# Attention of a two-layer encoder: slabs in the order K, Q, V, O, and the second pair's probabilities turned inside O's first half

**Profiler page.** One profiled execution on the slowest core, in us unless ns is written; L12 is line 12 of the kernel. 1 busy time (PEld: TensorE's weight loads), 2 busy tenths in 40 slices (PEclk: granted clock), 3 DMA queues, 4 the chain that ended last, 5 costly groups with the idle time before them and its releaser, 6 DMA issues.

```text
span 664.4 us, 10256 instructions; the slowest of 8 cores (661.6 to 664.4 us)
## 1 busy us (share of the span) xinstructions
PE 642.1 (97%) x4080; PEld 588.6 (89%) x4080; DVE 317.7 (48%) x733; ACT 251.9 (38%) x557; POOL 9.7 (1%) x23
## 2 busy tenths in 40 slices
PE   7999799999999999999999999999999899999995
PEld 6798689898898989899999999999999789999951
DVE  4797867869686865301544444410031722332322
ACT  5575665564747455103522222210053321322221
POOL 0000000000000000000200000000010000000000
PEclk8999999999999999999999999999999999999998
DMA  8753615251544424897476666666636536899940
GB/s 239 267 153 106 163 60 159 95 191 52 170 95 128 126 97 146 284 352 285 138 219 208 197 195 205 202 192 215 195 127 202 179 128 198 269 296 299 290 169 16
DMA packets 37801, 121.42 MB, mean 183 GB/s; under 512 B 4408, under 2 KB 8698, under 8 KB 37754
## 3 DMA queue, kind: packets, MB, share of 16 engines
q1 hardware_dynamic: 33482, 116.49, 55.6%
q10 hardware_dynamic: 4272, 4.28, 2.7%
HBM read 120.43 MB, written 0.33 MB: 182 GB/s over the span
## 4 chain that ended last, share of the span: by engine, by line
PE 90%; DVE 5%; ACT 2%; DMA 1%; issue 1%; SPq 0%; DVEq 0%
PE ps L453 17%; PE ps L595 12%; PE ps L395 12%; PE ps L224 9%; PE ps L218 6%; PE ps L217 6%; PE ps L216 6%; PE ps L604 3%; PE ps L554 2%; PE ps L482 2%; PE ps L404 2%; PE ps L473 2%; PE ps L318 1%; DMA raw<-in_slabs 1%; PE ps L300 1%; PE ps L387 1%
## 5 line engine op out<-in xcount | busy, mean ns | idle before, releaser
L216 PE MATMUL ps<-hs,whi 128*128 128x512 f32 x192 | 78.3, 408 | 0.0
L218 PE MATMUL ps<-hs,wlo 128*128 128x512 f32 x192 | 75.8, 395 | 0.0
L217 PE MATMUL ps<-hs,whi 128*128 128x512 f32 x192 | 75.7, 394 | 0.0
L453 PE MATMUL ps<-hs,more 128*128 128x194 f32 x448 | 74.8, 328 | 0.1
L453 PEld LDWEIGHTS ps<-hs,more 128*128 128x128 f32 x448 | 73.7, 189 | 0.7 <-ACT hs L843 0.6
L1010 DVE SCALAR_TENSOR_TENSOR cacc<-xbc,par,cacc 128x511 f32<-128x511 f32 (+3 forms) x96 | 63.8, 666 | 5.9 <-ACT cacc L713 3.6
L224 PE MATMUL ps<-hw,raw 128*128 128x194 f32 (+1 forms) x384 | 66.2, 328 | 0.0
L224 PEld LDWEIGHTS ps<-hw,raw 128*128 128x128 f32 x384 | 64.1, 189 | 0.6
L595 PE MATMUL ps<-hs,more 128*128 128x128 f32 x448 | 50.8, 275 | 1.5 <-DVE hs L1335 1.5
L595 PEld LDWEIGHTS ps<-hs,more 128*128 128x128 f32 x448 | 50.3, 192 | 1.6 <-issue 1.6
L1193 DVE SCALAR_TENSOR_TENSOR mix<-ps,par,rpost 128x194 f32<-128x194 f32 (+1 forms) x16 | 6.5, 409 | 93.2 <-ACT rpost L652 93.2
(11 more groups left out here) (218 smaller groups left out, 977.3 us busy)
## 6 DMA issues: line engine op xcount, KB each, us to landing
raw<-in_slabs SPq DMA_DIRECT2D x112, 512.0 KB, 5.4
more<-in_slabs SPq DMA_DIRECT2D x104, 512.0 KB, 5.4
csb<-cs_scratch ACTq DMA_DIRECT2D x8, 514.0 KB, 5.2
h<-in_x SPq DMA_DIRECT2D x8, 256.0 KB, 8.9
par<-in_par SPq DMA_DIRECT2D x1, 306.0 KB, 10.5
rows<-in_rows SPq DMA_DIRECT2D x1, 256.0 KB
out<-down SPq DMA_DIRECT2D x2, 128.0 KB, 2.6
wdt<-in_wdt SPq DMA_DIRECT2D x1, 128.0 KB, 4.4
```

The lines of the kernel that those rows point to most:

```text
L216: pe.matmul(ps[:, bank, :], wh, k.hs[:, c, 0, :], start=(c == 0), stop=False)
L217: pe.matmul(ps[:, bank, :], wh, k.hs[:, c, 1, :], start=False, stop=False)
L218: return pe.matmul(ps[:, bank, :], wl, k.hs[:, c, 0, :], start=False, stop=(c == KT - 1))
L453: up = lambda n, c, bank: pe.matmul(ps[:, bank, 0:NU], weights(n, c), k.hs0[:, c, :], start=(c == 0), stop=(c == KT - 1))
```

**Old kernel.**

| | before |
|---|---|
| time, median of 3 runs | 666.77 us |
| profiled execution: its time, its span | 666.1 us, 664.4 us |
| TensorE busy | 642.1 us (97%) |
| VectorE busy | 317.7 us (48%) |
| ScalarE busy | 251.9 us (38%) |
| share of TensorE in the chain that ended last | 90% |
| mean granted TensorE clock of that core | 0.992 |
| attention, from the first K/V matmul to the last of O, in the chain | 494.0 to 550.6 us |

**Computes.**

```python
def rmsnorm(x, w): ...                       # fp32, mean of squares over the channels

# one shared K/V after the first layer, then a layer of attention and an FFN
kv = rmsnorm(h, kv_norm) @ w_kv + b_kv        # (L, 512): K 4 heads x 64, V 4 heads x 64
k, v = jnp.split(kv, 2, axis=-1)
mix = swa_sink_attention(rmsnorm(h, b_norm_pre[j]), w_q[j], b_q[j], sinks[j], w_o[j], b_o[j], k, v)
h = h + rmsnorm(mix, b_norm_post[j])
ffn = conv_ffn(rmsnorm(h, f_norm_pre[i]), f_up[i], f_conv_w[i], f_conv_b[i], f_down[i])
h = h + rmsnorm(ffn, f_norm_post[i])

def swa_sink_attention(h, w_q, b_q, sinks, w_o, b_o, k, v):
    q = (h @ w_q + b_q).reshape(b, nc, CHUNK, N_KV_HEADS, Q_PER_KV, ATT_HEAD_DIM)     # 16 query heads
    kb, vb = chunk_band(k), chunk_band(v)     # own chunk of 64 frames and the one before
    s = jnp.einsum('bcqhgd,bckhd->bchgqk', q, kb) * (ATT_HEAD_DIM ** -0.5)            # masked
    p = jax.nn.softmax(jnp.concatenate([s, sink], axis=-1), axis=-1)[..., :-1]        # learned sink
    o = jnp.einsum('bchgqk,bckhd->bcqhgd', p, vb).reshape(b, L, Q_DIM)
    return o @ w_o + b_o
```

**Change tried.** The slabs come in the order K, Q, V, O. The first four that are worked side by side are K's two and two of the queries, whose scaled input ScalarE now writes in the same loop. V's two slabs stand between the last queries and scores 2; V is turned after scores 2, and scores 3 come after the transposes of the probabilities 0 and 1. Transposes 2 and 3 stand after six column tiles of O's first half, their product with V after the seventh. PSUM banks are dealt out anew, and the filler in front of O goes from 6 matmuls to 2.

```diff
-WARM = (9, 10, 4, 8, 6, 10)
+WARM = (9, 10, 4, 8, 2, 10)
 LATE = 4
-SCORE_BANKS = ((7, 0), (1, 2), (4, 5), (7, 0))
-HALF_BANKS = ((5, 0), (4, 6))
-VALUE_BANKS = ((6, 1), (3, 2))
+Q_ORDER = (0, 4, 1, 2, 3, 5, 6, 7)
+SCORE_BANKS = ((7, 0), (1, 4), (7, 0), (1, 4))
+HALF_BANKS = ((7, 4), (5, 6))
+VALUE_BANKS = ((5, 6), (2, 3))
+MIX_BANKS = (0, 1)
...
     post_squares(1, NV)
     keep_clock(WARM[1], 7, 256).then_inc(k.warmed, 1)
     kv = lambda n, c, bank: pe.matmul(ps[:, bank, 0:NV], weights(n, c), k.hk[:, c, :], start=(c == 0), stop=(c == KT - 1))
-    first_slabs([(KV0 + j, j, kv) for j in range(4)], k.part_done, KT, lambda step: step == KT and pre_squares(1, NV), 1)
-
-    def query_slab(t):
-
-        slab_ready(QS0 + t)
-        for c in range(KT):
-            if t == 0:
-                pe.wait_ge(k.hq_done, c + 1)
-            last = pe.matmul(ps[:, 5 + t // 4, (t % 4) * P:(t % 4 + 1) * P], weights(QS0 + t, c), k.hq[:, c, :],
-                             start=(c == 0), stop=(c == KT - 1))
-        last.then_inc(k.slab_used, 1)
+
+    def query(n, c, bank):
+
+        t = Q_ORDER[n - QS0]
+        if n < QS0 + 2:
+            pe.wait_ge(k.hq_done, c + 1)
+        return pe.matmul(ps[:, 2 + t // 4, (t % 4) * P:(t % 4 + 1) * P], weights(n, c), k.hq[:, c, :],
+                         start=(c == 0), stop=(c == KT - 1))
+
+    first_slabs([(KV0, 0, kv), (KV0 + 1, 1, kv), (QS0, 2, query), (QS0 + 1, 3, query)], k.part_done, KT,
+                lambda step: step == KT and pre_squares(1, NV), 1)
     def scores(u):
...
         pe.wait_ge(k.qz_done, u + 1)
         pe.wait_ge(k.kv_done, kt + 1)
         if u == 1:
-            pe.wait_ge(k.kv_scaled, 3)
-        if u == 2:
+            pe.wait_ge(k.kv_scaled, 2)
+        if u >= 2:
+            pe.wait_ge(k.masked, u - 1)
+        if u == 3:
             pe.wait_ge(k.vtok_done, 1)
-        if u == 3:
-            pe.wait_ge(k.masked, 1)
         for t in range(4):
             last = pe.matmul(ps[0:NQ, SCORE_BANKS[u][t // 2], (t % 2) * NV:(t % 2 + 1) * NV], k.qz[:, kt * 4 + t, h, :], k.kp[:, kt, :],
                              start=True, stop=True)
         last.then_inc(k.scores_ready, 1)
-    for t in range(KT):
-        query_slab(t)
-        if t == 2:
-            pe.wait_ge(k.kv_done, 4)
-            for kt in range(2):
-                pe.transpose(ps[:, 4, kt * P:(kt + 1) * P], k.vp[:, kt, 0:P], k.ident[:, :])
-                last = pe.transpose(ps[0:CH, 4, (2 + kt) * P:(3 + kt) * P], k.vp[:, kt, P:NV], k.ident[:, :])
-            last.then_inc(k.vtok_ready, 1)
-        if t == 5:
-            scores(0)
-            scores(1)
-    scores(2)
-    scores(3)
+    def v_tokens():
+        pe.wait_ge(k.masked, 2)
+        pe.wait_ge(k.kv_done, 4)
+        for kt in range(2):
+            pe.transpose(ps[:, 4, kt * P:(kt + 1) * P], k.vp[:, kt, 0:P], k.ident[:, :])
+            last = pe.transpose(ps[0:CH, 4, (2 + kt) * P:(3 + kt) * P], k.vp[:, kt, P:NV], k.ident[:, :])
+        last.then_inc(k.vtok_ready, 1)
     def values(u):
...
         a, b = VALUE_BANKS[u % 2]
         pe.wait_ge(k.probs_done, u + 1)
         if u == 0:
+            pe.wait_ge(k.kv_scaled, 4)
+        if u == 1:
             pe.wait_ge(k.qz_done, 4)
-            pe.wait_ge(k.masked, 2)
         if u >= 2:
             pe.wait_ge(k.pta_done, u - 1)
             pe.wait_ge(k.ptb_done[0], u - 1)
...
         if h == 0:
             pe.wait_ge(k.masked, 3 + kt)
         r = slice(64 * h, 64 * h + 64)
-        pe.matmul(ps[r, (4, 7)[kt], 0:4 * NQ], k.vtok[:, kt, r], k.pta[u % 2][:, :, :], start=True, stop=False)
-        pe.matmul(ps[r, (4, 7)[kt], 0:4 * NQ], k.vtok[0:CH, 2 + kt, r], k.ptb[u % 2][:, :, :], start=False, stop=True).then_inc(k.o_ready, 1)
-
-    def o_columns(kt):
+        pe.matmul(ps[r, MIX_BANKS[kt], 0:4 * NQ], k.vtok[:, kt, r], k.pta[u % 2][:, :, :], start=True, stop=False)
+        pe.matmul(ps[r, MIX_BANKS[kt], 0:4 * NQ], k.vtok[0:CH, 2 + kt, r], k.ptb[u % 2][:, :, :], start=False, stop=True).then_inc(k.o_ready, 1)
+
+    def o_ready(kt):
         pe.wait_ge(k.o_done, kt + 1)
         if kt == 0:
...
             pe.wait_ge(k.padded, 2)
         for j in range(4):
             slab_ready(O0 + 4 * kt + j)
-        for m in range(KT):
+
+    def o_columns(kt, *ms):
+
+        for m in ms:
             for j in range(4):
                 kk = 4 * kt + j
                 last = pe.matmul(ps[:, HALF_BANKS[kt][m // 4], (m % 4) * P:(m % 4 + 1) * P], weights(O0 + kk, m), k.o2[:, kk, :],
...
             if kt and m == 3:
                 last.then_inc(k.half_ready, 1)
+    for i in range(2, 6):
+        slab(QS0 + i, 2, query)
+    scores(0)
+    scores(1)
+    for i in range(6, KT):
+        slab(QS0 + i, 3, query)
+    for i in range(2):
+        slab(VS0 + i, 5 + i, kv)
+    scores(2)
+    v_tokens()
     values(0)
     values(1)
+    scores(3)
     mix_values(0)
     mix_values(1)
-    keep_clock(WARM[4], 6)
-    o_columns(0)
+    keep_clock(WARM[4], 3)
+    o_ready(0)
+    o_columns(0, 0, 1, 2, 3, 4, 5)
     values(2)
     values(3)
+    o_columns(0, 6)
     mix_values(2)
     mix_values(3)
-    o_columns(1)
+    o_columns(0, 7)
+    o_ready(1)
+    o_columns(1, *range(KT))
     def sum_squares(done, half, bank):
...
         for c in range(KT):
             act.wait_ge(k.h_done, KT * t + c + 1)
             act.activation(dst[:, c, :], k.h[:, c, h0:SEQ], ACT.Copy, scale=col(k, name, off + c)).then_inc(k.part_done, 1)
+            if t:
+                act.activation(k.hq[:, c, :], k.h[:, c, SEQ - P:SEQ], ACT.Copy, scale=col(k, "b_pre", c)).then_inc(k.hq_done, 1)
             act.activation(k.sqs[:, c, 0:width], k.h[:, c, h0:SEQ], ACT.Square).then_inc(k.bsq_done, 1)
         act.wait_ge(k.sq_summed, 2 * t + 2)
         rsqrt(k.rpre[:, 0:width], ps[:, 7, 0:width]).then_inc(k.rstd_done, 1)
...
     mix_squares(1, KV0, NV)
     next_parts(1, "kvn", 0, k.hk, V0, NV)
-    for c in range(KT):
-        act.activation(k.hq[:, c, :], k.h[:, c, SEQ - P:SEQ], ACT.Copy, scale=col(k, "b_pre", c)).then_inc(k.hq_done, 1)
-    for i in range(4):
+
+    def kv_bias(i):
         act.wait_ge(k.kv_scaled, i + 1)
         dst = (k.kp if i < 2 else k.vp)[:, i % 2, :]
         act.activation(dst, k.kvs[i % 2][:, :], ACT.Identity, bias=col(k, "b_kv", i)).then_inc(k.kv_done, 1)
-    act.wait_ge(k.vtok_ready, 1)
-    act.activation(k.vtok[:, 0:2, :], ps[:, 4, 0:2 * P].rearrange("p (k d) -> p k d", k=2), ACT.Copy)
-    act.activation(k.vtok[0:CH, 2:4, :], ps[0:CH, 4, 2 * P:4 * P].rearrange("p (k d) -> p k d", k=2), ACT.Copy).then_inc(k.vtok_done, 1)
-
+
+    def v_tokens():
+        act.wait_ge(k.vtok_ready, 1)
+        act.activation(k.vtok[:, 0:2, :], ps[:, 4, 0:2 * P].rearrange("p (k d) -> p k d", k=2), ACT.Copy)
+        act.activation(k.vtok[0:CH, 2:4, :], ps[0:CH, 4, 2 * P:4 * P].rearrange("p (k d) -> p k d", k=2), ACT.Copy).then_inc(k.vtok_done, 1)
     def exp_scores(u):
         act.wait_ge(k.nmax_done, u + 1)
...
     def o_copy(kt):
         act.wait_ge(k.o_ready, 2 * kt + 2)
-        act.activation(k.o2[:, kt * 4:kt * 4 + 4, 0:NQ], ps[:, (4, 7)[kt], 0:4 * NQ].rearrange("p (i q) -> p i q", i=4), ACT.Copy).then_inc(k.o_done, 1)
-
+        act.activation(k.o2[:, kt * 4:kt * 4 + 4, 0:NQ], ps[:, MIX_BANKS[kt], 0:4 * NQ].rearrange("p (i q) -> p i q", i=4), ACT.Copy).then_inc(k.o_done, 1)
+
+    kv_bias(0)
+    kv_bias(1)
     exp_scores(0)
     exp_scores(1)
+    kv_bias(2)
+    kv_bias(3)
+    v_tokens()
     probs_by_keys(0)
     probs_by_keys(1)
     o_copy(0)
...
     dve.memset(k.qz[:, :, :, :], 0.0).then_inc(k.qz_zeroed, 1)
     boundary(1, "f_post", 0, V0, NV)
     dve.wait_ge(k.rstd_done, 5)
-    for i in range(4):
-        dve.wait_ge(k.slab_used, KV0 + i + 1)
-        if i >= 2:
+
+    def kv_scale(i):
+        if i < 2:
+            dve.wait_ge(k.slab_used, KV0 + i + 1)
+        else:
+            dve.wait_ge(k.slab_used, VS0 + i - 1)
             dve.wait_ge(k.kv_done, i - 1)
-        dve.tensor_tensor(k.kvs[i % 2][:, :], ps[:, i, 0:NV], k.rpre[:, 0:NV], ALU.mult).then_inc(k.kv_scaled, 1)
+        dve.tensor_tensor(k.kvs[i % 2][:, :], ps[:, (0, 1, 5, 6)[i], 0:NV], k.rpre[:, 0:NV], ALU.mult).then_inc(k.kv_scaled, 1)
     def queries(kt):
-        dve.wait_ge(k.slab_used, QS0 + 4 * kt + 4)
+        dve.wait_ge(k.slab_used, QS0 + (5, KT)[kt])
         if kt:
             dve.wait_ge(k.qz_done, 2)
-        own.link(dve.tensor_tensor(k.qs[:, :, :], ps[:, 5 + kt, :].rearrange("p (i q) -> p i q", i=4)[:, :, PAD:P],
+        own.link(dve.tensor_tensor(k.qs[:, :, :], ps[:, 2 + kt, :].rearrange("p (i q) -> p i q", i=4)[:, :, PAD:P],
                                    mid(k.rpre[:, NV - NQ:NV], 4), ALU.mult))
         b = k.par[:, COL["b_q"] + 4 * kt:COL["b_q"] + 4 * kt + 4].rearrange("p (i o) -> p i o", o=1)
         for h in range(2):
...
         return k.par[:, i:i + 4].rearrange("p (i o) -> p i o", o=1).to_broadcast([P, 4, NQ])
     dve.wait_ge(k.qz_zeroed, 1)
+    kv_scale(0)
+    kv_scale(1)
```

(11 more changed lines are left out.)

**Estimate beforehand.** TensorE was taken to bound the kernel, with matrix work unchanged; 3.7 us of waits and filler removed, less small added costs, gave about 3.4 us net: 666.8 - 3.4 = 663.4 us, range 662.4 to 665.0 us.

**After the run.** Run time went down by 0.68%.

| | before | after |
|---|---|---|
| time, median of 10 runs | 666.94 us | 662.0 us |
| profiled execution: its time, its span | 666.1 us, 664.4 us | 661.95 us, 660.1 us |
| shortest span of a core in it | 661.6 us | 657.2 us |
| attention stage, on every core | 72.7 us | 69.1 us |
| start of VectorE's last two operations to the end of the core | 4.5 to 4.8 us | 4.1 us |

The ratio of the times is 0.9932 with a 95% interval of 0.9913 to 0.9950, which is 4.5 us (3.3 to 5.8) off 666.9 us; the two medians differ by 4.9 us. Forecast were 3.4 us and 663.4 us.

The account below looks back on a forecast made before the run.

Parts of the forecast that it names:

- The waits for the queries and for the mask pass: Third scores' wait for queries, 1.0 us, and first mixing matmuls' wait for the mask pass, 1.3 us, were to be removed.
- Filler: In front of O: 4 matmuls fewer, 8 records of 0.112 us, 0.9 us removed; copy of o ends about where O begins.
- Splitting O's first half: In O: the second half's 0.5 us wait for the copy of o was to go, covered by m = 7 of the first.
- the second pair's probabilities would be ready in time: In O: exponentials and normalising take about 5 us, six columns give 5.4 us; later transposes should just find them done.
- The first step: First side-by-side slabs: only their first step was to start late, by 0.3 us, the cost added for TensorE.
- a step to take TensorE 1.1 us and ScalarE 1.02 us: First slabs: TensorE about 1.1 us per step; ScalarE 0.72 us plus 0.30 us for the query copy, just under it.
- The 0.1 us wait for V's copy: At the fourth scores: they may wait 0.1 us for V's copy, an added cost.
- All behind it is TensorE-bound, so the end moves with it: Behind attention: the kernel's end was to move by the net 3.4 us, from 666.8 to 663.4 us.

**Why the prediction was right in direction and cause, and short by 1.1 us.**

The main cause of the measured gain is that TensorE, which bounds the kernel, no longer waits inside attention: the stage from the sums of squares ahead of it to the last FFN fell from 72.7 to 69.1 us on every core of the two profiles, 3.6 of the 4.5 us (3.3 to 5.8) measured. V's two slabs in the place of the waits are worth 2.1 us of it, four filler matmuls fewer 0.8 us, O's first half split 0.6 us. Another 0.6 us came at the very end of the program and was not forecast. Forecast were 3.4 us in all; the interval does not exclude them, and what the forecast lacked is read from the traces.

- The waits for the queries and for the mask pass were forecast to go, 1.0 + 1.3 us: right, both are gone from the trace. With V's slabs put back among the first four in the changed kernel the stage took 71.2 us, so V's place is worth 2.1 us net, and the wait for the queries was back at 1.0 us.
- Filler, forecast 0.9 us for four matmuls fewer: the kernel before with only that changed had a stage shorter by 0.8 us. The missing tenth fits the copy of o (the product of the probabilities with V, copied by ScalarE): in that run O's first matmul began at 529.70 us, 0.06 us after the copy's end, and O's first half took 7.25 us in the chain for 7.15 us.
- Splitting O's first half so that the copy of o is not waited for, forecast 0.5 us: 0.62 us as the only change to the kernel before, and 0.63 us when taken out of the changed one. That the second pair's probabilities would be ready in time was right: in the changed kernel VectorE finished them at 533.87 us, and their transposes followed O's sixth column tile at 534.47 us with no wait, 0.6 us to spare.
- Costs: the first step of the side-by-side slabs was forecast to start 0.3 us late, and a step to take TensorE 1.1 us and ScalarE 1.02 us. The first step began 0.17 us later (5.73 us after the start of the sums, for 5.56 us); a step then took TensorE 1.1 us, and ScalarE had its own done in 0.89 us. At the first scores TensorE was 0.36 us later than the moved work explains: they began 27.45 us after the start of the sums before (515.93 us) and 22.17 us after (510.59 us), 5.28 us sooner, where V's two slabs (5.20 us) and its transposes (0.44 us) had left. The 0.1 us wait for V's copy did not come.
- Net 3.4 us for the stage, measured 3.6 us. The term that was sized too low is what stood behind the queries: between their end and the first matmul of the probabilities with V lay 6.10 us before (522.11 to 528.21), in which TensorE's work was the third and fourth scores (2.60 us) and 16 transposes (0.97 us). That leaves 2.53 us, where the two waits that the forecast took from the waits view sum to 2.3 us. After, the same stretch is 4.04 us (521.97 to 526.01) with V's transposes (0.44 us) in it, so nothing but work is left. The split of O was sized at 0.5 us and gave 0.62 us.
- "All behind it is TensorE-bound, so the end moves with it" is the step that failed. It held for 98.46 us, to VectorE's last two operations, alike in all kernels run wherever the clock was full. But the store of the output then ended 0.6 us sooner: VectorE's program had become one instruction shorter, by a wait that merged with another (955 of its instructions in the trace for 956), and the fetch of instructions that had run among the last stores came behind them. Adding one idle wait to the changed kernel brought the end, from VectorE's last two operations on, back from 4.1 us to 4.5 to 4.9 us; taking one from the kernel before brought it from 4.5 to 4.8 us to 4.1 us. That one instruction was enough is shown both ways in the traces; the ratios of the times, with intervals of 0.2 to 0.3% either way, cannot show it. The Trainium skill, Runtime: NRT & Kernel Launch, section Instruction fetch mechanics, says that each sequencer refills its instruction memory by a DMA queue of its own in blocks of 16 KB, at a cost that is mostly hidden. One of the two queues of instruction fetches here agrees in size (32 fetches, 0.52 MB), the other, to which the last fetch belongs, moved 8 KB at a time (15 fetches, 0.12 MB, in the kernel before); and beside the last stores a fetch was not hidden, it cost 0.6 us.

So of the 1.1 us by which the forecast fell short, 0.2 us lie in the stage and 0.6 us at the end. Of the 4.5 us, 4.2 are accounted for; the interval is too wide to say that anything is missing. One more contribution is possible and not shown. In the order of before the granted clock fell to half 1.0 to 2.0 us after the end of the wait for the mask pass on 9 of 32 cores, all of which had come into the stage at full clock, and this cost 1.5 to 3.2 us each. Six of the nine were in one execution, that of the kernel before with four filler matmuls fewer; two had only O's first half split, and one only a VectorE instruction less. The clock fell on none of the 24 cores of the changed kernel, the one with O's first half whole and the one with an idle VectorE wait. The filler in front of O cannot have set the falls off: they began 40.7 to 41.7 us after the start of the sums and the filler comes at 42.1 us. A time is that of the slowest of eight cores, so such a fall would count in some executions, and the spans leave room for it: over cores with a mean clock over 0.985, those of the changed kernel with an idle VectorE wait average 659.62 us (62 spans) and those of the kernel before, run alongside, 663.58 us (120 spans), 4.0 us apart, where the stage gives 3.6 us and the end nothing. Against it stands that the kernel before itself showed no such fall on its 8 cores, and that with V's slabs put back, and waits of 1.0 and 0.6 us with them, the four cores at full clock showed none either. The Trainium skill, TensorE: Matmul & The Clock Gate, section What's actually happening, describes such a fall as a gate between 2.4 and 1.2 GHz set by how busy TensorE has been. The trace agrees on one core of the kernel before with one VectorE instruction less: no matmul at all from 526 to 527 us, the clock at 0.50 from 529 us. The seven other cores waited as long at a clock that stayed at 1.00.

**What to carry to other kernels.**

Where the bounding engine waits in a chain of short steps on other engines, look for work of its own that depends on none of them (here V's two slabs, 5.2 us) and put it there; count as gain all of the time between two known points that is not work (here 2.53 us), not only the rows of the waits view (2.3 us). Filler that covers a wait which another engine ends anyway is worth only its length up to that engine's finish, here 0.8 of 0.9 us. And when a small difference stays after the stage has been explained, compare the last microseconds: one instruction more or less in an engine's program, here VectorE's, can decide what shares the DMA engines with the last store.

**What the runs showed of the hardware that was not expected.**

- One instruction more or less in VectorE's program moved the end of the kernel by 0.4 to 0.8 us: with an instruction fetch among the 256 KB of the last two stores these took 2.5 to 2.7 us to land (median of the two) instead of 2.3.
- With the query copy in the loop, ScalarE took 0.89 us for a step of three operations whose records add up to 1.18 us (0.44, 0.39 and 0.35); against the 0.72 us of the step without it the copy added 0.17 us, where a row of eight such copies took 0.30 us each.
- The wait of 1.3 us for the mask pass, which comes some 4 us after one of 1.0 us, was followed on 9 of 32 cores by a fall of the granted clock from 1.00 to 0.50, 1.0 to 2.0 us after its end, that cost 1.5 to 3.2 us; the other 23 cores went past it at full clock with the same waits.
